# Dense SwiGLU layer: the gated block turned by VectorE in 32x32 blocks into SBUF instead of by TensorE into PSUM

**Profiler page.** How to read it: one execution, slowest core, us unless ns; L and a number is a source line. 1 busy time by engine, 2 the same in 40 slices (tenths; PEclk the granted TensorE clock), 3 DMA queues, 4 the chain that set the end, 5 groups by cost and what they waited for, 6 DMA issues and landing times.

```text
span 1434.2 us, 47574 instructions
## 1 busy us (share of the span) xinstructions
PE 1422.7 (99%) x20752; PEld 1329.6 (93%) x20755; DVE 399.4 (28%) x697; ACT 338.3 (24%) x570; POOL 38.6 (3%) x60
## 2 busy tenths in 40 slices
PE   9999999999999999999999999999999999999998
PEld 6888888888788999999999999999999999999996
DVE  7886554567884200000000000000000000000045
ACT  7565444456344100100100100010010010010032
POOL 1020000000001000000000000000000000000000
PEclk9999999999999999999999999999999999999999
DMA  8477555366244999999999999999999999999990
GB/s 319 181 244 236 193 195 193 124 217 235 90 148 151 373 377 385 373 403 377 377 403 384 385 381 381 382 393 385 383 369 405 379 376 388 391 373 407 409 381 30
DMA packets 124312, 450.90 MB, mean 314 GB/s; under 512 B 14000, under 2 KB 14000, under 8 KB 124256
## 3 DMA queue, kind: packets, MB, share of 16 engines
q1 hardware_dynamic: 119952, 435.21, 80.7%
q0 software_dynamic: 4160, 14.85, 3.0%
q10 hardware_dynamic: 144, 0.03, 0.0%
HBM read 442.71 MB, written 7.34 MB: 314 GB/s over the span
## 4 chain that ended last, share of the span: by engine, by line
PE 98%; DVE 1%; DMA 1%; ACT 0%; issue 0%; POOL 0%; POOLq 0%; DVEq 0%; ACTq 0%
PE PS L963 57%; PE PS L525 10%; PE PS L527 10%; PE PS L526 10%; PE PS L961 4%; PE PS L989 3%; PE PS L576 1%; DMA SC<-in_ple_w_gate 1%; PE PS L820 0%; PE PS L944 0%; PE PS L666 0%; PE PS L594 0%; PE PS L930 0%; PE PS L1069 0%; PE PS L910 0%; PE PS L868 0%
## 5 line engine op out<-in xcount | busy, mean ns | idle before, releaser
L963 PE MATMUL PS<-raw,gain 128*32 128x384 f32 x2712 | 328.7, 491 | 0.0
L963 PE MATMUL PS<-SC,gain 128*32 128x384 f32 x2664 | 321.9, 491 | 0.0
L961 PE MATMUL PS<-raw,gain 128*32 128x128 f32 x2712 | 306.6, 273 | 0.0
L961 PE MATMUL PS<-SC,gain 128*32 128x128 f32 x2664 | 300.0, 273 | 0.1
L961 PEld LDWEIGHTS PS<-raw,gain 128*32 128x32 f32 x2712 | 295.1, 110 | 1.8 <-issue 1.6
L961 PEld LDWEIGHTS PS<-SC,gain 128*32 128x32 f32 x2664 | 290.2, 110 | 1.1 <-issue 0.3
L2003 DVE TENSOR_TENSOR junk<-junk,PS 128x384 f32<-128x384 f32 x56 | 31.1, 555 | 802.1 <-ACT junk L1391 789.0
L525 PE MATMUL PS<-w_hi,xT_hi 128*128 128x512 f32 x536 | 213.0, 397 | 0.5 <-DVE w_lo L1506 0.5
L527 PE MATMUL PS<-w_lo,xT_hi 128*128 128x512 f32 x536 | 209.0, 390 | 0.0
L526 PE MATMUL PS<-w_hi,xT_lo 128*128 128x512 f32 x536 | 208.6, 389 | 0.0
L963 PEld LDWEIGHTS PS<-raw,gain 128*32 128x32 f32 x2712 | 188.4, 108 | 0.0
(11 more groups left out here) (299 smaller groups left out, 1247.2 us busy)
## 6 DMA issues: line engine op xcount, KB each, us to landing
raw<-in_e_w_gu SPq DMA_DIRECT2D x226, 512.0 KB, 6.1
SC<-in_e_w_gu SPq DMA_DIRECT2D x222, 512.0 KB, 5.6
SC<-in_e_w_down SPq DMA_DIRECT2D x114, 512.0 KB, 6.0
raw<-in_e_w_down SPq DMA_DIRECT2D x110, 512.0 KB, 6.1
raw<-in_ffn_w_gu SPq DMA_DIRECT2D x44, 512.0 KB, 4.3
raw<-in_w_in_c SPq DMA_DIRECT2D x32, 512.0 KB, 4.6
raw<-in_ffn_w_down SPq DMA_DIRECT2D x22, 512.0 KB, 5.0
raw<-in_w_in_ab SPq DMA_DIRECT2D x20, 512.0 KB, 6.7
```

The costliest lines, as they stand in the source:

```text
L961: pe.matmul(PS[CAP:P, bank, k * P:(k + 1) * P], tokens[k], w[:, MAIN:N], start=start and k == 0, stop=stop, skip_group_check=True)
L963: m = pe.matmul(PS[32 * k:32 * (k + 1), bank, 0:MAIN], tokens[k], w[:, 0:MAIN], start=start, stop=stop, skip_group_check=True)
```

**Old kernel.**

| | before |
|---|---|
| median time of three runs | 1437.46 us |
| the profiled execution's own span | 1434.2 us |
| TensorE matmul, busy | 1422.7 us (99%) |
| TensorE weight load, busy | 1329.6 us (93%) |
| VectorE, busy | 399.4 us (28%) |
| ScalarE, busy | 338.3 us (24%) |
| TensorE in the chain that ended last | 98% |
| granted TensorE clock, 0 to 30, 100 to 130 and 260 to 280 us | 1.00 in every window read |
| VectorE busy from 126 to 270 us | 75.2 of 144 us |

**Reference program.**

```python
def swiglu(h, w_gu, w_down):
    gate, up = jnp.split(h @ w_gu, 2, axis=-1)
    return (jax.nn.silu(gate) * up) @ w_down

hn = rms_norm(x, norm_g[layer, 2])
ffn = swiglu(hn, ffn_w_gu[j], ffn_w_down[j])
x = x + rms_norm(ffn, norm_g[layer, 3])
```

**Patch.** After `hidden` has written `hh`, VectorE itself turns it: 16 transposes, each of which takes four 32x32 blocks (two token tiles, and even and odd columns) from 32 partitions to 32 others, into `h_turned` in SBUF. The four TensorE transposes of a block are gone; ScalarE and VectorE split the block from SBUF instead of from PSUM. ScalarE waits for the down product of the block before, ahead of writing `hT_hi`.

```diff
+        h_turned = SC[:, 3 * 1024:3 * 1024 + N]
...
-            def ffn_turn(n, b):
-
-                pe.wait_ge(h_ready, n)
-                hv = hh.rearrange("p (t q r) -> p t r q", t=T, r=2)
-                for r in range(2):
-                    for t in range(T):
-                        c = (r * T + t) * P
-                        m = pe.transpose(PS[:, 2 * (b % 2), c:c + P], hv[:, t, r, :], ident[:, :])
-                m.then_inc(hT_psum, 1)
...
-            ffn_turn(1, 0)
             gu_seg(3, 1)
             ffn_down(G_FFN + 4, 1, 0, True)
-            ffn_turn(2, 1)
...
             down_half(G_FFN + 13, 0, PAIRS)
-            ffn_turn(FB, 4)
             down_half(G_FFN + 13, 1, PAIRS)
...
-            def hT(n, b):
-                act.wait_ge(hT_psum, n)
-                act.activation(hT_hi[:, :], PS[:, b, :], ACT.Copy).then_inc(hT_act, 1)
+            def hT(n, it=0):
+
+                act.wait_ge(turned, 2 * it + n)
+                if n > 1:
+                    act.wait_ge(used, it * (2 * RING) + 2 * (G_FFN + 3 * n - 1))
+                act.activation(hT_hi[:, :], h_turned, ACT.Copy).then_inc(hT_act, 1)
...
+            def turn_hidden(n):
+
+                dve.wait_ge(h_ready, n)
+                blocks = h_turned.rearrange("p (r t c) -> p r t c", r=2, t=T)
+                for of in range(0, P, 32):
+                    for to in range(0, P, 32):
+                        m = dve.transpose(blocks[to:to + 32, :, :, of:of + 32],
+                                          hh.rearrange("p (t q r) -> p r t q", t=T, r=2)[of:of + 32, :, :, to:to + 32])
+                m.then_inc(turned, 1)
+
-            def hidden(n, b):
+            def hidden(n, b, first=False):
                 dve.wait_ge(silu_done, n)
+                if not first:
+                    dve.wait_ge(turned, n - 1)
...
                 m.then_inc(h_ready, 1)
-
-            def hT(n, b):
+                turn_hidden(n)
+
+            def hT(n):
                 dve.wait_ge(hT_act, n)
-                dve.tensor_tensor(hT_lo[:, :], PS[:, b, :], hT_hi[:, :].bitcast(F32), ALU.subtract).then_inc(hT_ready, 1)
+                dve.tensor_tensor(hT_lo[:, :], h_turned, hT_hi[:, :].bitcast(F32), ALU.subtract).then_inc(hT_ready, 1)
```

More of the change, by code:

```diff
@@ L221, in trunk @@
         pT_act, pT_ready = sem("pT_act"), sem("pT_ready")
-        gate_act = sem("gate_act")
+        gate_act, turned = sem("gate_act"), sem("h_turned")
         f_evac, q_evac, i_evac, g_evac = (
@@ L707, in _ @@
                 gu_seg(k, 1)
-            ffn_turn(1, 0)
             gu_seg(3, 1)
             ffn_down(G_FFN + 4, 1, 0, True)
-            ffn_turn(2, 1)
             ffn_gu(G_FFN + 5, 2)
             ffn_down(G_FFN + 7, 2)
-            ffn_turn(3, 2)
             def ffn_block(j, it):
@@ L717, in ffn_block @@
                 ffn_down(G_FFN + 10 + 3 * j, 2 * it + (j + 3), it)
-                ffn_turn(2 * it + (j + 4), 3 + j)
             with pe.Fori(0, PAIRS - 1) as it:
@@ L1215, in _ @@
             hi(20)
-            hT(1, 0)
+            hT(1)
             hi(21)
@@ L1220, in _ @@
             hi(22)
-            hT(2, 2)
+            hT(2)
             hi(23)
@@ L1226, in _ @@
             hi(26)
-            hT(3, 0)
+            hT(3)
             def ffn_block(j, it):
@@ L1237, in _ @@
                     ffn_block(j, it)
-                    hT(2 * it + (j + 4), 2 * ((3 + j) % 2))
+                    hT(j + 4, it)
             ffn_block(0, PAIRS)
-            hT(FB - 1, 2)
+            hT(4, PAIRS)
             ffn_block(1, PAIRS)
-            act.wait_ge(hT_psum, FB)
-            act.activation(hT_last[0], PS[:, 0, :].rearrange("p (k c) -> p k c", k=HK), ACT.Copy).then_inc(hT_act, 1)
+            act.wait_ge(turned, FB)
+            act.activation(hT_last[0], h_turned.rearrange("p (k c) -> p k c", k=HK), ACT.Copy).then_inc(hT_act, 1)
             def pT(n):
@@ L1393, in unit_hT @@
             def unit_hT(n):
-                act.wait_ge(hT_psum, n)
+                act.wait_ge(hT_psum, n - FB)
                 act.activation(he[:, :], PS[:, 2, 0:MAIN], ACT.Copy).then_inc(hT_ready, 1)
@@ L1714, in hidden @@
                 m.then_inc(h_ready, 1)
-            def hT(n, b):
+                turn_hidden(n)
+            def hT(n):
                 dve.wait_ge(hT_act, n)
-                dve.tensor_tensor(hT_lo[:, :], PS[:, b, :], hT_hi[:, :].bitcast(F32), ALU.subtract).then_inc(hT_ready, 1)
-            hidden(1, 0)
+                dve.tensor_tensor(hT_lo[:, :], h_turned, hT_hi[:, :].bitcast(F32), ALU.subtract).then_inc(hT_ready, 1)
+            hidden(1, 0, True)
             lo(20)
-            hT(1, 0)
+            hT(1)
             lo(21)
@@ L1739, in _ @@
                     ffn_block(j, it)
-                    hT(2 * it + (j + 4), 2 * ((3 + j) % 2))
+                    hT(2 * it + (j + 4))
             ffn_block(0, PAIRS)
-            hT(FB - 1, 2)
+            hT(FB - 1)
             ffn_block(1, PAIRS)
             dve.wait_ge(hT_act, FB)
-            dve.tensor_tensor(hT_last[1], PS[:, 0, :].rearrange("p (k c) -> p k c", k=HK), hT_last[0].bitcast(F32),
+            dve.tensor_tensor(hT_last[1], h_turned.rearrange("p (k c) -> p k c", k=HK), hT_last[0].bitcast(F32),
                               ALU.subtract).then_inc(hT_ready, 1)
```

**Outcome.** Run time went up by 0.59%.

The changed kernel takes 1445.72 us (median of four runs, 1445.19 to 1446.5) against 1437.26 us for the kernel before beside it: a ratio of 1.0059, 95% interval 1.0045 to 1.0074. That is 8.5 us slower, with the interval between 6.5 and 10.6 us. The profiled execution's span is 1443.4 us.

What follows compares the result with a forecast made beforehand. The prediction took TensorE to bound the stretch: -5.3 us saved, +2.8 and +3.0 us of waits at the first and last blocks, sum +0.5 us, plus half a microsecond for semaphores, gave 1438.4 us, range 1435.6 to 1442.

Steps and rivals of the forecast that it cites:

- TensorE bounds this stretch: From 113 to 273 us TensorE never stands; removing four transposes saves 0.48 us a block, 5.3 us over 11 blocks.
- The middle blocks hide the turning: In the middle blocks, VectorE's turning is covered by 10.9 us of TensorE's next gate and up products.
- The first and last blocks do not hide it: At the first and last down products, turning plus queued VectorE work makes TensorE stand 2.8 and 3.0 us.
- The forecast's own terms: Last block: product ends at 269.63, then turn 3.2, two subtractions 2.36, low half 0.69 us; queue said to end near 276.1.
- A VectorE transpose of 32 x 128 elements at 0.2 us: Each block adds 16 VectorE transposes, taken at 0.2 us apiece, 3.2 us a block.
- The 0.15 us: Price per VectorE operation of 128 elements, from seven in 1.04 us; sixteen transposes would take 2.4 us.
- The 0.27 us of 64 others: Price per VectorE operation of that length with a PSUM operand, 64 in 17.3 us; sixteen would make 4.4 us.
- The other way that was named: Strongest way to slower: VectorE transposes at 0.28 us, turn 4.5 us, both waits longer, about 1441 us; slower had chance 0.32.
- The sum took a wait to cost its own length: TensorE's end waits entered the sum as 2.8 and 3.0 us, with half a microsecond allowed beyond for semaphores.
- the forecast's sum of +0.5 us: Over the 11 blocks: -5.3 us of TensorE transposes, +2.8 us first-block wait, +3.0 us last-block wait.

**Why the change was slower, and where the prediction went wrong.**

The main cause: two of the 11 blocks, the first and the last, have no TensorE work ahead of their down product long enough to cover VectorE's turning and what is queued behind it. TensorE lost 4.65 us waiting at each, and what followed ran at half clock, which with the restart cost 1.63 and 2.49 us more: 13.4 us in all. The nine middle blocks gained, 0.51 us each. With TensorE's transposes kept for the first and last block alone, the kernel took 1432.5 us, 0.32% under the kernel before, where the full change took 1445.7 us, 0.59% over it.

Point by point:

- *TensorE bounds this stretch, so what leaves it leaves the span unless TensorE must wait.* Right. The four transposes of a block were priced at 0.48 us from the start times of the matmuls around them; with nine blocks turned on VectorE the distance from the first to the last down product shrank from 157.38 to 152.83 us, 0.51 us a block.
- *The middle blocks hide the turning.* Right: VectorE's busy time from 126 to 270 us rose from 75.2 to 118.5 us, and TensorE was busy for all 144 us.
- *The first and last blocks do not hide it, and the two weight subtractions in VectorE's queue lengthen the wait.* Right as to place and mechanism. The waits were forecast at 2.8 and 3.0 us, and measured 4.65 and 4.64. The forecast's own terms end the last block's queue at 275.9 us and not at 276.1, so the two should have come out alike.
- *A VectorE transpose of 32 x 128 elements at 0.2 us, 3.2 us a block.* This term was mis-sized: 0.316 us, 5.05 us a block. The 0.15 us that it leaned on came from seven short operations that overlapped: each took 0.22 us in the trace, and yet seven took only 1.04. The 0.27 us of 64 others hid the same: they took 0.344 us each (and 16 at 0.27 make 4.3 us, not the 4.4 given). The transposes took 0.303 us each and were spaced 0.316 apart, so none overlapped. The extra 1.85 us counted at both ends and made the two waits 3.5 us longer than forecast. The other way that was named, 0.28 us apiece and 1441 us, was closer and still too short. The Trainium skill (VectorE: DVE Perf Modes, "The TRN2 errata — SBUF-src ops pay a fixed extra latency per instruction") gives, from measured VectorE copies and adds, a fixed part of some 150 cycles of 0.96 GHz per instruction. With 128 elements at one a cycle that is an estimate of 0.29 us for a transpose, and the trace's 0.303 us agrees.
- *The sum took a wait to cost its own length.* This is the term that was missing. The granted clock went to 0.50 behind both waits, and the matmuls started every 0.43 us instead of 0.23. With part of each wait filled by matmuls of zeros the clock stayed at 1.00, and the kernel took 1442.4 us instead of 1445.7, although the waits were as long as before. Of the 4.1 us behind the two waits the clock is 3.8; the other 0.3 us is the restart, which stayed.

Put together: the forecast's sum of +0.5 us, plus 3.5 us for longer waits, plus 4.1 us for clock and restart, is +8.1 us, or 7.8 with the saving as measured; 8.5 were measured, with an interval from 6.5 to 10.6. That VectorE's order shares in the wait shows in one more run: with the low half put ahead of the two weight subtractions at both ends, each wait fell to 3.0 us and the kernel took 1442.0 us. The direction, slower, had been given a chance of 0.32, by way of a longer turn; of the clock nothing was said.

**What to carry to other kernels.**

Work moved off the bounding engine was paid for at the ends of the pipeline, where a block has no neighbour to hide behind: here it paid to change the middle blocks and leave the ends as they were. Price a short operation by the spacing of operations like it, and check in the trace whether those overlapped; these sixteen did not, and a block had to wait for the sum of them. A wait of the matrix engine can cost more than its length, because the clock behind it has to be counted too.

**What the runs showed of the hardware.**

In the profiled executions TensorE's granted clock went to 0.50 at both waits of 4.65 us and, with the low half put first, behind both waits of 3.0 us, there only some 0.8 us after the matmuls had resumed; with 14 matmuls of zeros in the 4.65 us gap, which left 1.45 us of it idle at the end, it stayed at 1.00. The Trainium skill (TensorE: Matmul & The Clock Gate, "The HAM clock gate (the "warmup" mystery)") says that an idle TensorE is put back to half rate, and that activity releases it; these traces agree, with 0.43 us a matmul at 0.50 and 0.23 at 1.00.

The length of a wait does not settle it alone. Other stages of the launch have shorter waits, and the one near its end looks almost the same before the change and after it:

```profile
1398.33 2.04 PE L1069 MATMUL PS<-raw,junk 96*128 96x512 f32 x4 [2.00 <-DVE raw L2139]
1405.94 2.26 PE L1055 MATMUL PS<-raw,junk 96*128 96x512 f32 x4 [2.02 <-DVE raw L2141]
```

In the kernel before (first line) the clock stayed at 1.00 behind it; in the changed kernel it stood at 0.50 from 1408 to 1410 us, and the next transposes started 7.96 us after the line shown instead of 6.33. Of the seven waits of 2.0 to 2.3 us in the five traces the clock fell to 0.50 at four and stayed at 1.00 at three. So one such wait in one trace does not say whether the clock will fall, and part of the difference between two profiled executions can come from such a place; whether this one goes with the change, no run shows.

VectorE's f32 transposes of 32 x 128 elements, with input and output in SBUF, 12 of the 16 in a block from one group of 32 partitions to another, took 299 to 308 ns over 176 of them, and did not overlap with each other. Each writes another group of 32 partitions than the one before it, while the seven operations that overlapped all ran over the same 128 partitions; whether that is the reason, no run shows. Only this one size was run, so how much of it is fixed was not measured.
